# Expert rows gathered in quarters and turned by VectorE

**Trace summary.** How to read it: one execution, slowest core, us unless ns; L and a number is a source line. 1 busy time by engine, 2 the same in 40 slices (tenths; PEclk the granted TensorE clock), 3 DMA queues, 4 the chain that set the end, 5 groups by cost and what they waited for, 6 DMA issues and landing times. The chain is left out here.

```text
span 1131.5 us, 15113 instructions
## 1 busy us (share of the span) xinstructions
PE 1054.8 (93%) x4912; PEld 484.1 (43%) x4912; DVE 609.3 (54%) x1344; ACT 420.8 (37%) x956; POOL 122.7 (11%) x196
## 2 busy tenths in 40 slices
PE   5899989999999998979999999988999999999945
PEld 2564433344455445644444444444333333333312
DVE  2500799999899999767675343344132232232246
ACT  5421853540595623666776222121111111111113
POOL 0302000000000031330000000011011111111042
PEclk9999999999999997799999999989899999999988
DMA  9703516620500040653000121147579496478248
GB/s 340 245 9 96 224 45 257 223 78 0 112 1 1 1 129 26 186 163 79 1 1 24 50 78 52 68 188 309 216 270 396 176 410 232 176 275 317 88 169 328
DMA packets 72565, 170.83 MB, mean 151 GB/s; under 512 B 26567, under 2 KB 43063, under 8 KB 62121
## 3 DMA queue, kind: packets, MB, share of 16 engines
q1 hardware_dynamic: 57996, 122.79, 30.7%
q0 software_dynamic: 14496, 47.12, 11.5%
HBM read 237.20 MB, written 23.91 MB: 231 GB/s over the span
## 5 line engine op out<-in xcount | busy, mean ns | idle before, releaser
L1509 PE MATMUL psum<-mem 128*64 128x512 f32 x768 | 172.1, 601 | 3.7 <-DMA mem<-in_w_exp_up 2.6
L1009 PE MATMUL psum<-mem 128*128 128x512 f32 (+1 forms) x384 | 147.8, 541 | 1.4 <-DVE mem L2074 0.8
L1029 PE MATMUL psum<-mem 128*128 128x512 f32 x320 | 140.7, 595 | 0.0
L1398 PE MATMUL psum<-mem 128*128 128x512 f32 x256 | 113.1, 595 | 0.7 <-issue 0.7
L1009 PEld LDWEIGHTS psum<-mem 128*128 128x128 f32 x384 | 71.7, 190 | 68.9 <-issue 58.8
L1509 PEld LDWEIGHTS psum<-mem 128*64 128x64 f32 x768 | 53.8, 138 | 103.9 <-issue 100.0
L1029 PEld LDWEIGHTS psum<-mem 128*128 128x128 f32 x320 | 59.9, 190 | 77.6 <-issue 76.3
L1533 PE MATMUL psum<-mem 128*64 128x512 f32 x384 | 87.6, 598 | 2.4 <-DVE mem L2607 2.4
L2615 DVE TENSOR_TENSOR mem<-psum,mem 128x256 f32<-128x256 f32 x24 | 10.2, 424 | 143.2 <-ACT mem L2014 143.2
L2170 DVE TENSOR_SCALAR_CACHE_REDUCE marks<-mem,top_try_low 128x384 uint16<-128x384 uint16 (+2 forms) x96 | 84.5, 942 | 0.6
L2605 DVE SCALAR_TENSOR_TENSOR mem<-psum,mem 128x1024 f32<-128x1024 f32 x24 | 30.8, 1284 | 90.8 <-PE psum L1533 90.8
(11 more groups left out here) (409 smaller groups left out, 1395.3 us busy)
## 6 DMA issues: line engine op xcount, KB each, us to landing
mem<-in_w_exp_gate SPq DMA_DIRECT2D x48, 1024.0 KB
mem<-in_w_exp_up SPq DMA_DIRECT2D x48, 1024.0 KB
mem<-in_w_exp_down SPq DMA_DIRECT2D x48, 1024.0 KB
mem<-in_w_ada SPq DMA_DIRECT2D x24, 1024.0 KB, 15.0
y_of_slot<-mem POOLq DMA_DIRECT2D x24, 512.0 KB, 4.1
mem<-in_x_prompt SPq DMA_DIRECT2D x16, 512.0 KB, 4.6
mem<-in_w_in SPq DMA_DIRECT2D x3, 2048.0 KB, 7.6
h_rows<-mem POOLq DMA_DIRECT2D x8, 512.0 KB, 2.9
```

Source lines behind the costliest of these rows:

```text
L1009: mm = pe.matmul(bank[0:rows(i), 0:width], h_t[:, k, cols(i)], w[:, k, 0:width], start=(k == 0), stop=(k == KT - 1))
L1029: mm = pe.matmul(bank[:, 0:n_t], w[:, k, c0:c0 + P], h_t[:, k, t0:t0 + n_t], start=(k == 0), stop=(k == KT - 1))
L1398: mm = pe.matmul(psum[0:r, 2 * (p % 2) + c, :], mix_t[:, k, cols(i)], w_out[:, k, c * 512:(c + 1) * 512], start=(k == 0), stop=(k == KT - 1))
L1509: mm = pe.matmul(psum[half_rows(half), 2 + u, :].rearrange("p (n f) -> p n f", n=2), x_slot_t[:, u, k, half_rows(half)], gate_up_w[2 * u + ...
```

**Old kernel.**

| What | Value |
|---|---|
| Time, median of 3 runs | 1130.85 us (1130.0 to 1131.64) |
| Span of the profiled execution | 1131.5 us |
| TensorE (PE) busy | 1054.8 us, 93% |
| VectorE (DVE) busy | 609.3 us, 54% |
| ScalarE (ACT) busy | 420.8 us, 37% |
| GpSimd (POOL) busy | 122.7 us, 11% |
| L1509, gate/up product | 172.1 us, x768 |
| L1533, down product | 87.6 us, x384 |
| L2615, SwiGLU product on DVE | 10.2 us busy, 143.2 us idle before it |

**Computes.**

```python
def hmoe(h, w_rg, b_rg, w_re, b_re, w_eg, w_eu, w_ed):
    ...                                  # top group, then top 2 of its 4 experts
    gates = jnp.sum(jax.nn.one_hot(eid, N_EXPERTS, dtype=jnp.float32) * weights[..., None], axis=-2)
    out = jnp.zeros_like(h)
    for e in range(N_EXPERTS):
        a = jax.nn.silu(h @ w_eg[e]) * (h @ w_eu[e])
        out = out + gates[..., e:e + 1].astype(h.dtype) * (a @ w_ed[e])
    return out
...
    h2 = modulate(rms_norm(x, norm2_g), sh_m, sc_m)
    x = x + g_m * hmoe(h2, w_rg, b_rg, w_re, b_re, w_eg, w_eu, w_ed)
```

**Patch.** Each step's gather becomes four indirect DMAs. The one for q fills column range q of the slot tile; in partition group g (32 partitions) it brings quarter g of the row of slot 32q + r. The index for it is 4 times the token number plus g, and a small product with a selection matrix brings the token numbers to the partitions that need them. One VectorE transpose in 32x32 blocks then gives the layout that the eight transposes on TensorE gave. Those transposes and ScalarE's copy are gone, and the gather after next waits for the VectorE transpose. SyncE asks for step 1's weights once the indices are known instead of once the first gather has landed. The placeholder product ahead of the loop that keeps TensorE busy runs 7 times instead of 4.

```diff
--- before.py
+++ after.py
@@ -96,6 +96,8 @@
         "place_no": np.broadcast_to(np.arange(BLK)[None, :], (P, BLK)),
         "run_on": np.broadcast_to(np.arange(TILES * EG)[None, :] % EG > 0, (P, TILES * EG)),
         "low_bits": np.broadcast_to([2.0 ** (LOW_BITS - 1 - i) for i in range(LOW_BITS)], (P, LOW_BITS)),
+        "quadrant": (s // QUAD == np.arange(P // QUAD)[None, :]),
+        "quadrant_no": s // QUAD,
         "eps": np.full((P, 1), EPS),
         "one": np.ones((P, 1)),
     }
@@ -388,7 +390,9 @@
         ended = at(R0 + 2070, NE)
         expert_f = at(R0 + 2240, 2, STEPS)
         X_SLOT = R0 + 2324
-        x_slot = at(X_SLOT, 2, D)
+        ids_spread = at16(R0 + 2104, P // QUAD, STEPS)
+        sel16 = at16(R0 + 2152, P)
+        x_slot = at(X_SLOT, 2, P // QUAD, D // (P // QUAD))
         assert X_SLOT + 2 * D <= G
         slot_i = sb("slot_i", [P, 2 * TILES], I32)
         expert_i = sb("expert_i", [1, 2, STEPS], I32)
@@ -397,7 +401,7 @@
         slot_token = at16(G + 4672, 2 * TILES, BLOCKS)
         slot_low32 = at(G + 5632, 2 * TILES, BLK)
         slot_w = at(G + 6784, 2 * TILES, BLOCKS)
-        ids_i = sb("ids_i", [P, STEPS], I32)
+        ids_i = sb("ids_i", [P, P // QUAD, STEPS], I32)
 
         W_DOWN = 2 * KT * DE
         gate_up_w = [at(n * W_SLOT, 2, KT, DE) for n in range(4)]
@@ -502,7 +505,7 @@
         s_logits_kept = sem("s_logits_kept")
         s_logits = sem("s_logits")
         s_routed = sem("s_routed")
-        PICKED, GROUPS_CENTRED, EXPERTS_ENDED, TOKENS_MARKED, EXPERTS_KNOWN, WEIGHTS_MARKED, SLOTS_KNOWN = 1, 2, 3, 4, 5, 6, 7
+        PICKED, GROUPS_CENTRED, EXPERTS_ENDED, TOKENS_MARKED, EXPERTS_KNOWN, IDS_SPREAD, WEIGHTS_MARKED, SLOTS_KNOWN = 1, 2, 3, 4, 5, 6, 7, 8
         s_ranks = sem("s_ranks")
         s_ids_turned = sem("s_ids_of_slots")
         s_x_slot_t = sem("s_x_slot_t")
@@ -731,7 +734,7 @@
                 for half in e:
                     load_down(j, half, e[half], {"cond": is_new[half]})
 
-            sp.wait_ge(s_xs[0], 16)
+            sp.wait_ge(s_ids_known, 1)
             fetch_gate_up(1)
             fetch_down(1)
             fetch_gate_up(2)
@@ -860,6 +863,7 @@
             pool.wait_ge(s_h2, 1)
             pool.tensor_copy(lt16, K("s_lt_t"))
             pool.tensor_copy(ones16, K("ones"))
+            pool.tensor_copy(sel16.rearrange("p (q c) -> p q c", c=QUAD), K("sel4").unsqueeze(1).to_broadcast([P, P // QUAD, QUAD]))
             pool.tensor_copy(place16, K("place_no"))
             pool.tensor_copy(token16, K("token_no")).then_inc(s_pool_steps, 1)
             for p, i in enumerate(OUT_ORDER):
@@ -872,8 +876,12 @@
             pool.wait_ge(s_h2d[0], 16 * 5)
             pool.wait_ge(s_h2d[1], 16 * 4)
 
+            h2_quarters = h2_dram.rearrange("t (q c) -> (t q) c", q=P // QUAD)
+
             def gather_x(j):
-                pool.indirect_dma_start(x_slot[:, j % 2, :], None, h2_dram, bass.IndirectOffsetOnAxis(ids_i[:, j:j + 1], axis=0)).then_inc(s_xs[j % 2], 16)
+                for q in range(P // QUAD):
+                    pool.indirect_dma_start(x_slot[:, j % 2, q, :], None, h2_quarters,
+                                            bass.IndirectOffsetOnAxis(ids_i[:, q, j:j + 1], axis=0)).then_inc(s_xs[j % 2], 16)
 
 
             gather_x(0)
@@ -881,7 +889,7 @@
             GATHERED_BEFORE = 2
             for j in range(STEPS + GATHERED_BEFORE):
                 if j + GATHERED_BEFORE < STEPS:
-                    pool.wait_ge(s_x_slot_turned, j + 1)
+                    pool.wait_ge(s_x_slot_t, j + 1)
                     gather_x(j + GATHERED_BEFORE)
                 if j >= GATHERED_BEFORE:
                     stored = j - GATHERED_BEFORE
@@ -1487,15 +1495,8 @@
 
             pe.wait_ge(s_routed, TOKENS_MARKED)
             of_slots((2, 0), slot_low, slot_token, range(TILES)).then_inc(s_ids_turned, 1)
-
-            def turn_x(j):
-
-                pe.wait_ge(s_xs[j % 2], 16 * (j // 2 + 1))
-                if j >= 1:
-                    pe.wait_ge(s_x_slot_t, j)
-                for k in range(KT):
-                    t = pe.transpose(psum[:, k // 4, (k % 4) * P:(k % 4 + 1) * P], x_slot[:, j % 2, k:D:KT], ident)
-                t.then_inc(s_x_slot_turned, 1)
+            pe.wait_ge(s_routed, IDS_SPREAD)
+            pe.matmul(psum[:, 4, 0:P // QUAD * STEPS], sel16, ids_spread.rearrange("p q j -> p (q j)"), start=True, stop=True).then_inc(s_ids_turned, 1)
 
             def gate_up(j):
 
@@ -1534,12 +1535,9 @@
                                            down_w[2 * u + half][:, m, c * 512:(c + 1) * 512], start=(m == 0), stop=(m == 1))
                 mm.then_inc(s_down, 1)
 
-            keep_clock(4)
-            turn_x(0)
+            keep_clock(7)
             for j in range(STEPS):
                 gate_up(j)
-                if j + 1 < STEPS:
-                    turn_x(j + 1)
                 if j >= 1:
                     down(j - 1)
                 if j == 0:
@@ -1994,28 +1992,18 @@
             act.wait_ge(s_routed, GROUPS_CENTRED)
             act.activation(grp, grp, ACT.Exp)
             act.activation(col9[:, 2, :], col9[:, 2, :], ACT.Exp).then_inc(s_act_steps, 1)
-            act.wait_ge(s_ids_turned, 1)
-            act.activation(ids_i[:, :], psum[:, 2, 0:STEPS], copy).then_inc(s_ids_known, 1)
-
-
-            def keep_x(j):
-
-                act.wait_ge(s_x_slot_turned, j + 1)
-                if j >= 2:
-                    act.wait_ge(s_gate_up, j - 1)
-                act.activation(x_slot_t[:, j % 2, :, :].rearrange("p (c k) t -> p c (k t)", c=2), psum[:, 0:2, :], copy).then_inc(s_x_slot_t, 1)
-
-            keep_x(0)
+            act.wait_ge(s_ids_turned, 2)
+            act.activation(ids_i.rearrange("p q j -> p (q j)"), psum[:, 4, 0:P // QUAD * STEPS], ACT.Identity, scale=float(P // QUAD),
+                           bias=K("quadrant_no")).then_inc(s_ids_known, 1)
+
             for j in range(STEPS):
                 u = j % 2
                 act.wait_ge(s_gate_up, j + 1)
                 if j >= 2:
                     act.wait_ge(s_hid, j - 1)
                 act.activation(silu_g[:, u, :], psum[:, 2 + u, 0:DE], ACT.Silu).then_inc(s_silu_g, 1)
-                if j + 1 < STEPS:
-                    keep_x(j + 1)
                 if j == 0:
-                    act.wait_ge(s_ids_turned, 2)
+                    act.wait_ge(s_ids_turned, 3)
                     act.activation(weight_of.rearrange("p n j -> p (n j)"), psum[:, 5, 0:2 * STEPS], copy).then_inc(s_ids_known, 1)
                 act.wait_ge(s_hid_turned, j + 1)
                 if j >= 2:
@@ -2570,6 +2558,11 @@
             step(dve.scalar_tensor_tensor(col9[:, 3, :], col9[:, 2, :], 1.0, col9[:, 3, :], ALU.add, ALU.mult))
             step(dve.reciprocal(w_pair[:, 0, :], col9[:, 3, :]))
             step(dve.tensor_tensor(w_pair[:, 1, :], w_pair[:, 0, :], col9[:, 2, :], ALU.mult))
+            dve.wait_ge(s_ids_turned, 1)
+            own.did(dve.tensor_tensor(ids_spread, psum[:, 2, 0:STEPS].unsqueeze(1).to_broadcast([P, P // QUAD, STEPS]),
+                                      K("quadrant").unsqueeze(2).to_broadcast([P, P // QUAD, STEPS]), ALU.mult))
+            own.wait()
+            dve.sem_inc(s_routed, 1)
             own.did(dve.tensor_tensor(slot_low32, K("place_no").unsqueeze(1).to_broadcast([P, 2 * TILES, BLK]), over(pair_low, 2 * TILES, BLK), ALU.is_equal))
             own.did(dve.tensor_tensor(slot_w, slot_block, over(w_pair.rearrange("p n i -> p (n i)"), 2 * TILES, BLOCKS), ALU.mult))
             own.wait()
@@ -2607,8 +2600,20 @@
                 dve.scalar_tensor_tensor(halves_of(y_rows[:, u, :]), psum[:, 6:8, :], weight_of[:, 1, j:j + 1],
                                          halves_of(y_rows[:, u, :]), ALU.mult, ALU.add).then_inc(s_y_rows, 1)
 
+            def turn_x(j):
+
+                u = j % 2
+                dve.wait_ge(s_xs[u], 64 * (j // 2 + 1))
+                if j >= 2:
+                    dve.wait_ge(s_gate_up, j - 1)
+                dve.transpose(x_slot_t[:, u, :, :].rearrange("p k (q t) -> p q k t", t=QUAD),
+                              x_slot[:, u, :, :].rearrange("p q (c k) -> p q k c", k=KT)).then_inc(s_x_slot_t, 1)
+
+            turn_x(0)
             for j in range(STEPS):
                 u = j % 2
+                if j + 1 < STEPS:
+                    turn_x(j + 1)
                 dve.wait_ge(s_silu_g, j + 1)
                 if j >= 2:
                     dve.wait_ge(s_hid_turned, j - 1)
```

More of the change, by code:

```diff
@@ L473, in hybrid_decoder_step @@
         s_ids_known = sem("s_ids_known")
-        s_x_slot_turned = sem("s_x_slot_turned")
         s_y_rows = sem("s_y_rows")
```

**Effect.** The edit saved 1.4% of the run time.

The changed kernel takes 1116.39 us (median of 4 runs, 1113.53 to 1118.77), against 1131.24 us for the kernel before (4 runs): ratio 0.9861, 95% interval 0.984 to 0.9882. That is a gain of 14.9 us, half of the 27 us that were forecast, and inside the range. The two profiled executions are 18.0 us apart (spans 1131.5 and 1113.5 us). A span is some 1.7 us shorter than the device time of the same execution (1113.5 against 1115.17 us after). These 3.1 us are why the spans are further apart than the medians.

A forecast was written before the change was run, and what follows sets the result against it. TensorE was taken to bound the expert loop, near the DMA limit in places. From 1131 us: 31 off for shorter steps, 5 added for stalls, 1 off for the start, giving 1104 us, range 1092 to 1118.

The forecast's parts named there:

- Main cause of the gain: Expert loop: TensorE sets the pace, no wait in its 12.13 us step; taking the eight transposes off it shortens each step.
- The size of a step's gain: Expert loop: 1.09 us a step for sure, up to 1.61 us; taken as 1.35 us for 23 steps, 31 us.
- the upper bound: Expert loop: 1.61 us gained a step if two half-width products follow each other at their usual spacing.
- VectorE hidden: Expert loop: VectorE, idle for half of it, has a whole step for the turn; a 1,024-column pass took 1.28 us.
- The DMA limit: Expert loop: stretches with DMA engines 97% busy at 394 GB/s can't shrink by 10%; stalls and falling clock cost 5 us.
- The feared way to a slower kernel: Expert loop: 1 KB-packet gathers land late, TensorE waits, 2 us lost a step above the gain, about 1146 us; slower: 0.07.
- the start of the loop: Before and at step 1: later first product and earlier weights about cancel; net 1 us gained.
- The two effects of the forecast: Loop start: first product moves from 780.1 to about 783 us; step 1's weights, asked some 3.5 us earlier, remove a wait.

**Why the prediction was right in kind and half in size.**

**Main cause of the gain.** It was predicted that TensorE sets the pace of the expert loop without a wait, and that taking its eight transposes away shortens every step. That held. Steps went from 12.13 to 10.89 us, and the kernel from 1131.2 to 1116.4 us. With eight unread transposes put back on TensorE in each step and all else left as changed, steps were 12.06 us apart and the kernel took 1138.9 us, 22.5 us more than the changed one. So the time that the transposes took on TensorE is the cause of the gain, and ScalarE's copy and the waits between engines are at most 0.07 us a step.

**The size of a step's gain.** It was put at 1.09 us for sure and up to 1.61 us, and taken as 1.35 us for 23 steps, 31 us. The down product did follow at the usual 0.43 us between its first weight load and the last of gate/up, as the upper bound assumed. The bound left out that a down product behind full-width transposes starts with both column halves together, while one behind another half-width product starts them one after the other and lasts 3.96 us instead of 3.59 us. Measured: 1.24 us a step, 28.5 us for 23 steps. The pause ahead of a full-width load is seen both before and after: 0.95 us between the last half-width load and the next full-width one, against 0.43 us between half-width loads. The Trainium skill, "TensorEngine Tiling (Array Packing)", section on tiling modes, says that changing the tiling mode drains the engine. The trace agrees for the change from half to full width, with these 0.95 us; the other way the next loads began 0.12 us after the last full-width one had ended.

**VectorE hidden.** It was assumed that VectorE has time for the turn. It does: the turn takes 2.03 us, more than the 1.28 us of the pass that it was judged by, and VectorE still idles 94.6 us over the 24 steps for ScalarE's result ahead of the SwiGLU product. The Trainium skill, "VectorE: DVE Perf Modes", section on the three transpose paths, says that VectorE turns only 32x32 blocks and gives the result in SBUF. That would be why the rows must come in quarters by partition group, and why ScalarE's copy out of PSUM could go. The kernel agrees in so far as its turn reads and writes SBUF; no run here shows another block size.

**The DMA limit.** 5 us were set aside for stretches in which the weights would land late. Two places in the loop were longer, 5.8 us in all, where the DMA engines were busy for 98% and 100% of the window at 388 and 403 GB/s. The weights of a step are requested when the buffer of two steps before is free. At the first place TensorE needed them 16.9 us after the request before the change and 14.5 us after it with the shorter steps, and there they took 16.8 us. With half of the gate and up bytes left out, both waits were gone, and with whole rows gathered in one request they stayed (5.3 us). So late weights are the cause and the small packets are not. The size of the waits is less sure: with a longer placeholder product and all weights loaded they came to 1.5 us in the one trace taken, and why is open. The feared way to a slower kernel, gathers of 1 KB packets landing later than their two steps, did not come about: VectorE waited for a gather only twice, both times at the start.

**The step that failed: the start of the loop.** It was said to cancel: the first product about 3 us later for the three extra gather requests, the early weights giving that back, 1 us gained in net. The stretch from the product that finds the token numbers to the first down product became 3.5 us longer. Two of the 23 sets of transposes lay in it, worth 2.5 us, so the start cost 6.0 us where 1 us was forecast as a gain. The kernel with the transposes put back, which keeps this cost and has no such gain, took 1138.9 us against 1130.8 us before. From the token product to the first gate/up product it took 17.30 us instead of 9.31 us, 8.0 us more where 3 us were forecast. Of that the additional step for the indices is 0.9 us, as the forecast allowed for in kind; the gather is 7.3 us, and from the turn to the product it is 0.2 us less. The two effects of the forecast were added one by one, but they act on each other. From the first gather request to the turn of the rows, on VectorE where not said otherwise, the traces show:

| | Weights asked for after the gather | Weights asked for early |
|---|---|---|
| One request, whole rows | 4.56 us (turn on TensorE) | 4.66 us (turn on TensorE), 4.70 us (on VectorE) |
| Four requests, quarter rows | 7.25 us | 11.84 us |

One request is off before the weights are asked for, and loses at most 0.1 us. Of four, the last two leave among the weights' requests, and their rows share the DMA engines with 4 MB; that is 4.6 us on top of the 2.7 us for the requests themselves. TensorE was idle for 7.0 us meanwhile, and its first product then took 9.76 us. With the placeholder product kept up until then, the same product took 7.09 us. The forecast had no term for this slower product, 2.7 us. What the early weights gave back is that step 1 no longer waited 2.62 us and no longer ran slow (9.04 us before, 7.09 us after). Early weights beside a split gather are worth only 1.8 us in the trace: with the request moved back behind the first gather, the kernel took 1119.4 us against 1116.4 us, with ranges that overlap. Alone on the kernel before they gave a ratio of 0.9991 (0.9976 to 1.0005), though they took the wait and the slow product out of its trace.

**The sum.** In the profiled executions the forecast of 27 us is missed by 2.5 us in the steps' gain (31 against 28.5 us), 0.8 us in the stalls and 7.0 us in the start. That leaves some 16.8 us, and the stretches ahead of the token product and behind the loop came out 1.2 us shorter, which is no part of the change: 18.0 us. The medians are 14.9 us apart. The other 3.1 us come from which executions were profiled: before the change one about 1.9 us above the median (an estimate from its span of 1131.5 us), after it one 1.2 us below the median. The measured 1116.4 us lies only 1.6 us inside the stated range of 1092 to 1118 us, and nothing in the prediction allowed for the start to cost this much; that it still fell inside is owed to the width of the range.

**What to carry to other kernels.**

Where one engine runs without a wait, moving its work to an engine with slack gives that work's time in every step. Take this time from where the next instruction can start, pauses and staggered halves included, and not from the work's own duration. A request split into several must be looked at together with whatever is requested next: the last part sets the landing, and it is the part that meets the traffic. Once the steps are shorter, look at the windows where the DMA engines were already at 97%, because part of the gain is given back there.

**What was not expected of the hardware.**

- The down product (two halves of 64 columns) took 3.96 us from its first load to the next full-width one where it followed another half-width product, and 3.59 us where it followed full-width work. In the second case both halves start together (four loads in 0.20 us).
- After 6.2 to 7.5 us of idle the gate/up product took 9.1 to 9.8 us, after 2.3 to 2.6 us it took 8.5 to 9.0 us, and after 1.5 us or less 7.09 us. After 1.9 us it took 7.09 us in one trace and 8.75 us in another, and the second product of the kernel with the transposes put back took 8.64 us with no idle ahead of it, so the idle just before does not decide alone. The granted clock was 0.67 of full speed in the changed kernel's window 780 to 787 us and 0.72 from 787 to 797 us, so a part of that time lay at the lower level, 1.2 GHz. With the placeholder kept up it was 1.00 in both windows, 2.4 GHz.
- A block transpose of 128x1024 floats on VectorE, with a stride of eight elements on its input, took 2.03 us, where a two-operand pass over as many elements took 1.28 us.
- Four indirect requests of 128 quarter rows cost GpSimd 0.96 us each, as one of whole rows did (0.97 us): the time of a request didn't go by its bytes. The very first request took 1.4 us in either kernel.
